# A hybrid decoder trunk on one core: gate products inside the first norm, weights handed over at stage borders, attention projection columns regrouped, tables loaded one stage earlier

**Profiler page.** One profiled execution on the slowest core, in us unless ns is written; L12 is line 12 of the kernel. 1 busy time (PEld: TensorE's weight loads), 2 busy tenths in 40 slices (PEclk: granted clock), 3 DMA queues, 4 the chain that ended last, 5 costly groups with the idle time before them and its releaser, 6 DMA issues. The chain is left out here.

```text
span 3984.0 us, 52142 instructions
## 1 busy us (share of the span) xinstructions
PE 3487.5 (88%) x18285; PEld 2867.8 (72%) x18285; DVE 1916.3 (48%) x3316; ACT 1149.0 (29%) x2081; POOL 955.0 (24%) x918
## 2 busy tenths in 40 slices
PE   5988989986889999999799866885898699999998
PEld 4666766664789999888677723543366599999786
DVE  3244551223745545354445565899223655454343
ACT  3222222222511111233322144673353411111232
POOL 0000000001344444333111131121333244443332
PEclk6989999996989999999899666896898899999999
DMA  2111101101511111355221014363434311111454
GB/s 68 41 33 33 33 17 43 38 12 55 170 48 46 44 46 45 92 156 158 80 76 48 19 41 146 129 219 109 144 91 140 116 48 42 47 42 39 140 167 136
DMA packets 153898, 318.42 MB, mean 80 GB/s; under 512 B 22825, under 2 KB 73050, under 8 KB 153710
## 3 DMA queue, kind: packets, MB, share of 16 engines
q1 hardware_dynamic: 130414, 261.23, 21.0%
q0 software_dynamic: 16384, 44.06, 3.4%
q10 hardware_dynamic: 6912, 10.77, 0.9%
HBM read 287.49 MB, written 28.47 MB: 79 GB/s over the span
## 5 line engine op out<-in xcount | busy, mean ns | idle before, releaser
L57 PE MATMUL f_ps<-h,f_w 128*128 128x384 f32 (+1 forms) x2112 | 690.7, 327 | 22.9 <-POOL f_w L1309 22.9
L58 PE MATMUL f_ps<-h,f_w 128*128 128x384 f32 (+1 forms) x2112 | 688.4, 326 | 0.0
L59 PE MATMUL f_ps<-h,f_w 128*128 128x384 f32 (+1 forms) x2112 | 686.5, 325 | 0.0
L57 PEld LDWEIGHTS f_ps<-h,f_w 128*128 128x128 f32 x2112 | 398.2, 189 | 23.2 <-POOL f_w L1309 23.2
L58 PEld LDWEIGHTS f_ps<-h,f_w 128*128 128x128 f32 x2112 | 399.5, 189 | 0.0
L59 PEld LDWEIGHTS f_ps<-h,f_w 128*128 128x128 f32 x2112 | 398.6, 189 | 0.0
L1307 POOL TENSOR_TENSOR f_w<-f_w,f_one 128x1024 fp32r<-128x1024 f32 x88 | 210.7, 2395 | 572.6 <-PE f_ps L59 563.7
L413 DVE TENSOR_TENSOR d_w<-d_w 128x1024 fp32r<-128x1024 f32 x132 | 195.5, 1482 | 308.5 <-ACT d_w L352 307.6
L57 PE MATMUL d_psy<-d_w,d_l 128*128 128x512 f32 x792 | 311.4, 393 | 15.0 <-DVE d_w L413 15.0
L58 PE MATMUL d_psy<-d_w,d_l 128*128 128x512 f32 x792 | 310.5, 392 | 0.0
L59 PE MATMUL d_psy<-d_w,d_l 128*128 128x512 f32 x792 | 310.4, 392 | 0.0
(11 more groups left out here) (455 smaller groups left out, 6283.4 us busy)
## 6 DMA issues: line engine op xcount, KB each, us to landing
d_w<-in_w_down SPq DMA_DIRECT2D x132, 512.0 KB, 3.6
f_w<-in_w_up SPq DMA_DIRECT2D x88, 512.0 KB, 3.6
r_w<-in_w_rec SPq DMA_DIRECT2D x16, 1024.0 KB, 5.8
a_ring<-in_pool_ck POOLq DMA_DIRECT2D x64, 256.0 KB, 4.8
a_ring<-in_pool_ck SPq DMA_DIRECT2D x64, 256.0 KB, 4.5
a_ring<-in_pool_cv SPq DMA_DIRECT2D x64, 256.0 KB, 4.5
a_ring<-in_pool_cv POOLq DMA_DIRECT2D x64, 256.0 KB, 4.7
r_w<-in_w_out_rec SPq DMA_DIRECT2D x24, 512.0 KB, 3.7
```

What stands on the lines that cost most here:

```text
L57: pe.matmul(out, lhs[0], rhs[0], start=first, stop=False)
L58: pe.matmul(out, lhs[0], rhs[1], start=False, stop=False)
L59: return pe.matmul(out, lhs[1], rhs[0], start=False, stop=last)
```

**Old kernel.**

| | us |
|---|---|
| median of 3 runs | 3982.97 |
| lowest, highest | 3980.81, 3984.17 |
| the profiled execution | 3985.69 |
| its span | 3984.0 |

**Reference program.**

```
# layer 0, mixer: hgrn2 and mLSTM from one projection; its last 8 columns are gates
qa, fa, ia, ga, qb, kb, vb, ob, gt = split_cols(h @ w_in, REC_COLS)
gt = gt.reshape(B_, T, 2, H_B) + b_gates
ig, lf = gt[:, :, 0], jax.nn.log_sigmoid(gt[:, :, 1])
# ... recurrences along the rows, then y @ w_out, sandwich norm
# each layer then: gated ConvFFN
ug, uv = jnp.split(h @ w_up, 2, axis=-1)       # 1024 -> 2 x 2816
y = (silu(causal_conv3(ug)) * uv) @ w_down     # 2816 -> 1024
# layer 1, mixer: differential attention and indexed sparse attention
qc, kc, vc, qd, kd, vd, qi, ki, wi = split_cols(h @ w_in, ATT_COLS)
# ATT_COLS = 512, 512, 512, 512, 128, 128, 256, 64, 4; all but vc, vd, wi are rotated
```

**Change tried.** Five parts.

1. **Gates.** The gate products move into `norm_rows`. The weights are laid out with 36 columns (4 input gates in columns 0 to 3, 4 forget gates in 32 to 35, zeros between) and are the stationary side; the tokens are streamed, 384 or 304 at a time, so that the result already has gates as rows. DVE zeroes the tile, SP waits for that and loads the eight columns by two strided DMAs, behind x tile 0 and the gain and ahead of the identity matrix. The 8-column products, the 18 transposes and their copies in `gate_rows` go.
2. **First up weights.** `project_add_norm` of stage r, at its step `s == STEPS`, loads the first two half blocks of up weights, and POOL splits them behind its last split of activations. `ffn_up` begins with them in place.
3. **First down weights.** POOL in `ffn_up` splits the first down-weight tile, and stage d begins with it (`E0 = 1`: ACT and DVE skip step 0).
4. **Attention projection.** Groups 4 and 5, once 512 and 68 columns, are 324 (kd, vd, ki, w_i) and 256 columns (the four qi heads). The store of ki, the `w_i` scaling and a 64-column copy move from group 5 to group 4; the transposes of an item go from 3 and 1 to 2 and 2.
5. **Tables.** The 37 table loads move from SP's start in the attention to its start in `att_project`, and the waits for them in the attention go.

The diff, cut to its core:

```diff
 def norm_rows(...)
+        wg = sb("wg", [P, KD, GF + H])            # GF = 32
...
             for m in range(NT):
                 if m == 1:
                     sp.dma_start(gn[:], gain).then_inc(gain_in, 16)
+                    sp.wait_ge(wg_zero, 1)
+                        sp.dma_start(wg[:, :, 0:H], w_gates[:, :, 0:H]).then_inc(wg_in, 16)
+                        sp.dma_start(wg[:, :, GF:GF + H], w_gates[:, :, H:2 * H]).then_inc(wg_in, 16)
                     for dst, src in consts:
...
+            def gate_products(c):
+                t0, tw = CH[c]
+                if c == 0:
+                    pe.wait_ge(wg_in, 32)
+                pe.wait_ge(h_done, TG * (c + 1))
+                for k in range(KD):
+                    mm = pe.matmul(gates[:, c, 0:tw], wg[:, k, :], h_t[:, k, t0:t0 + tw], start=(k == 0), stop=(k == KD - 1))
+                mm.then_inc(gates_done, 1)
...
+                if m % TG == 0 and m:
+                    gate_products(m // TG - 1)
+            gate_products(NT // TG - 1)
 def gate_rows(...)
+            for t0, tw in CH:
+                nc.scalar.activation(fr[:, t0:t0 + tw], gates[GF:GF + H, c, 0:tw], ACT.Identity,
+                                     bias=bg[:, 1:2]).then_inc(f_out, 1)
...
+                link(nc.vector.tensor_scalar(ir[:, t0:t0 + tw], gates[0:H, c, 0:tw], bg[:, 0:1], None, ALU.add))
+def split_first(nc, pool, first, loaded, high, split):
+    w2, w_sb, _ = first
+    pool.wait_ge(loaded, 16)
+    nc.gpsimd.tensor_copy(w2[:, 0, :], w_sb[:]).then_inc(high, 1)
+    pool.wait_ge(high, 1)
+    nc.gpsimd.tensor_tensor(w2[:, 1, :], w_sb[:], w2[:, 0, :].bitcast(F32), ALU.subtract).then_inc(split, 1)
+    pool.wait_ge(split, 1)
 def project_add_norm(..., first=None, up=None)
             for s in range(2, END):
+                if up and s == STEPS:
+                    sp.dma_start(up_w[:], up_dram[0:P, :]).then_inc(up_in, 16)
+                    sp.wait_ge(up_split, 1)
+                    sp.dma_start(up_w[:], up_dram[P:2 * P, :]).then_inc(up_in, 16)
...
+            if up:                                # POOL, behind all its steps
+                for two in range(2):
+                    pool.wait_ge(up_in, 16 * (two + 1))
+                    nc.gpsimd.tensor_copy(up_w2[:, two, 0], up_w[:]).then_inc(up_high, 1)
+                    pool.wait_ge(up_high, two + 1)
+                    nc.gpsimd.tensor_tensor(up_w2[:, two, 1], up_w[:], up_w2[:, two, 0].bitcast(F32),
+                                            ALU.subtract).then_inc(up_split, 1)
 def att_project(...)
+            for dst, src in tables:
+                sp.dma_start(dst, src).then_inc(tables_in, 16)
...
-            return 512 if g < 5 else 68
+            return {4: 324, 5: 256}.get(g, 512)
...
-                if g == 5:
-                    link(nc.vector.tensor_scalar(w_i[0:r, m, :], x[:, 64:68], H ** -0.5, None, ALU.mult))
-                    link(nc.vector.tensor_copy(x[:, 64:P], x[:, 0:64]))
+                if g == 4:
+                    link(nc.vector.tensor_scalar(w_i[0:r, m, :], x[:, 320:324], H ** -0.5, None, ALU.mult))
+                    link(nc.vector.tensor_copy(x[:, 320:384], x[:, 256:320]))
 attention
-            for j in range(4):
-                for h in range(H):
-                    for c in range(2):
-                        r0, r1 = 32 * j + 8 * h + 4 * c, 32 * j + 4 * h
-                        sp.dma_start(sel_c[r0:r0 + 4], a["sel"][r1:r1 + 4]).then_inc(sel_in, 16)
-            for q in range(4):
-                sp.dma_start(sel_back[32 * q:32 * q + 32], a["sel_back"]).then_inc(sel_in, 16)
-            sp.dma_start(neg_new[96:P], a["neg_rows"]).then_inc(sel_in, 16)
...
-            dve.wait_ge(sel_in, 16 * SELS)
```

More of the change, by code:

```diff
@@ L88, with norm_rows @@
 TG = 3
-def norm_rows(nc, tag, const, consts, x_in, gain, h_t):
+GF = 32
+def norm_rows(nc, tag, const, consts, x_in, gain, h_t, w_gates, gates):
     ident = const["ident"]
@@ L132, in _ @@
                     sp.dma_start(gn[:], gain).then_inc(gain_in, 16)
+                    sp.wait_ge(wg_zero, 1)
+                    with nc.allow_non_contiguous_dma(reason="eight gate columns"):
+                        sp.dma_start(wg[:, :, 0:H], w_gates[:, :, 0:H]).then_inc(wg_in, 16)
+                        sp.dma_start(wg[:, :, GF:GF + H], w_gates[:, :, H:2 * H]).then_inc(wg_in, 16)
                     for dst, src in consts:
@@ L218, in project_add_norm @@
         STEPS = NG * kb
-        w_sb = sb("w", [P, 2, D])
+        w_sb = [sb(f"w{i}", [P, D]) for i in range(2 - (1 if first else 0))] + ([first[1]] if first else [])
         w2 = sb("w2", [P, depth, 2, D], F32R)
@@ L470, in level_width, with gate_rows @@
     return (NT - 1) * P if b >= 16 else (TP if b >= 4 else T)
[L473 removed]
+def gate_rows(nc, const, consts, gates, b_gates, m0, lb_logits, rows, cols, lb, one_lb, m_out):
     ident = const["ident"]
@@ L523, in _ @@
         def _(sp):
-            for dst, src in ((wg[:], w_gates), (bg[:], b_gates.partition_broadcast(P)), (m0s[:], m0), (lg[:], lb_logits)):
+            for dst, src in ((m0s[:], m0), (lg[:], lb_logits)):
                 sp.dma_start(dst, src).then_inc(loaded, 16)
+            with nc.allow_non_contiguous_dma(reason="eight gate biases"):
+                sp.dma_start(bg[:], b_gates.rearrange("(two h) -> h two", two=2)).then_inc(loaded, 16)
             for dst, src in consts:
@@ L1216, with ffn_up @@
 GW = TP + 2 + DB * (DT + 2)
-def ffn_up(nc, tag, h2, a_t, w_up, conv, conv_state, conv_out):
+def ffn_up(nc, tag, h2, a_t, w_up, conv, conv_state, conv_out, w_sb, w2, first):
     with ExitStack() as ctx:
@@ L1278, in one @@
                     for c, (t0, tw) in enumerate(CH):
-                        if c == 0:
-                            pe.wait_ge(split_done, 2 * j + two + 1)
+                        if c == 0 and not first:
+                            pe.wait_ge(split_done, 2 * j + two - 1)
                         if not first:
@@ L1407, with att_project @@
 KL = LAST
-def att_project(nc, const, consts, h_t, w_att, w_att_i, q_all, kc_t, v_c, kd_t, v_d, qi_t, ki_t, w_i, outs):
+def att_project(nc, const, consts, tables, h_t, w_att, w_att_i, q_all, kc_t, v_c, kd_t, v_d, qi_t, ki_t, w_i, outs):
     ident = const["ident"]
@@ L1484, in cols, with w_from, w_count @@
         def cols(g):
-            return 512 if g < 5 else 68
+            return {4: 324, 5: 256}.get(g, 512)
+        def w_from(g, k):
+            if g < 4:
+                return [(0, w_att[g, :, k, :])]
+            if g == 4:
+                return [(0, w_att[4, :, k, 0:256]), (256, w_att_i[:, k, :])]
+            return [(0, w_att[4, :, k, 256:512])]
+        def w_count(q):
+            return 16 * sum(len(w_from(*divmod(x, KD))) for x in range(q % NS, q + 1, NS))
         @block.gpsimd
@@ L1653 @@
 SW = 512 + KL
-SELS = 8 * H + 5
 PAD = -3e38
@@ L2691, in attention_mixer @@
             tiles, consts = const_tiles(rt, ["rope"])
-            att_project(nc, dict(const, **tiles), consts, h_t, a["w_att"], a["w_att_i"], q_all, kc_t, v_c, kd_t, v_d, qi_t, ki_t, w_i,
+            att_project(nc, dict(const, **tiles), consts, tables, h_t, a["w_att"], a["w_att_i"], q_all, kc_t, v_c, kd_t, v_d, qi_t, ki_t, w_i,
                         (a["kc"], a["vc"], a["kd"], a["vd"], a["ki"]))
```

181 lines of the change are left out of this document (91 added, 90 removed).

**Forecast.** TensorE, busy 88% of the span, was taken as the bound, standing still at stage borders. Terms -10 - 16 - 6.4 - 31 - 4.0 = -67.4 from 3985.7 gave 3918.3, 3916 on the median's scale; range 3900 to 3942.

**Outcome.** Run time went down by 1.6%.

| | before | changed |
|---|---|---|
| median, us | 3983.57 (3980.81 to 3984.29, 4 runs) | 3923.07 (3915.53 to 3925.41, 4 runs) |
| ratio | | 0.9844, 95% interval 0.9832 to 0.9856 |
| span of the profiled execution | 3984.0 | 3920.0 |

What follows compares the result with a forecast made beforehand.

Steps and rivals of the forecast that it cites:

- Gates: -10: Norm and gate block: gate products moved into the norm start the scan earlier, 10 us saved (from -17 to about +3).
- I take 3: Start of the norm: delay by the `wg` load of 16-byte runs, 3 us, between 1.2 and 8.
- Up weights: -16: Both borders into the up stage: TensorE starts with the block, 8.4 us at each, 16 us saved for both.
- Down weights: -6.4: Both borders into the down stage: TensorE waits only for POOL, 3.4 us less at each, 6.4 us saved.
- Projection: -31: Attention projection, groups 4 and 5: 104.6 us become 73.7 with columns 324 and 256, if TensorE's clock holds.
- Stalls between groups of 5 as before: Attention projection: stalls between groups stay 5 us, plus 2 us for a clock that comes back late.
- Tables: -4.0: Attention start: TensorE's standstill of 5.20 us falls to 1.21, 4.0 us saved (0 to 7.8).
- Clock: Attention projection: group 5 stays at the low clock, saving 50 us instead of 67, time 3933; chance 0.2.
- Dear gate products: Norm: 36 columns no cheaper, low clock throughout, load 8 us; gates worth nothing or cost 3, 3926 to 3929; chance 0.12.
- Contention: Tails before the up stages: DVE waits out POOL's operations, losing 15 of up weights' 16 us, 3931; chance 0.06.
- Short runs: Norm: `wg` load holds up identity and x tiles, time 3983 and above; loss or no change, chance 0.05.
- Nothing at the borders: Stage borders: a later wait takes the place of each one removed, 22 us less saved, 3938; chance 0.04.

Runs made afterwards that it cites:

- the version with one load: Changed kernel with the gate weights loaded in one DMA and spread to the 36 columns by two DVE copies: 3920.40 us, ratio 0.9839.
- the kernel with wide products: Kernel before, with group 5 of the attention projection streaming 256 columns of which 68 are used: 3969.99 us, ratio 0.9959.
- The two runs that took it away: Changed kernel with up weights loaded and split in the up stage again: 3934.16 us; changed kernel with them split ahead of the tail: 3925.68 us.
- both undoing runs: Changed kernel with first up weights split in the up stage again: 3934.16 us; with first down weights split in the down stage again: 3929.63 us.

**Why the prediction was right.**

**The forecast of the whole,** 3916 in 3900 to 3942, holds with 3923. It is the likeliest case that came true, with errors of both signs inside it: the gates gave 5 us more than forecast at their stage, the projection 8 less. That these two offset each other in part is luck, and the total was 7 us short.

**Gates: -10, measured -14.9** at the recurrent stage's start and 12 in the median. The mechanism was right; three sizes were off. "I take 3" for the delay by the load was 1.9 (first transpose 11.1 against 9.3; 1.0 to 2.0 over nine profiles with this load), and it is the load's form that costs it, as the version with one load shows. The delay reaches TensorE through x tile 1 and ACT; the identity matrix, which the prediction names too, has landed by 6.0. The Trainium skill ("DMA: Bandwidth & Descriptors", Specifications: 512 bytes for full rate) points the same way, but the delay stayed far below the 13.6 worked out from it. "I take 7.1" for a chunk was 5.9, 6.8 and 4.3, at granted clocks of 0.91, 0.79 and 1.00.

And the transposes got shorter: TensorE spends 12.0 us on them instead of 15.8 (11.5 to 13.4 in the eleven profiles with early gates, 15.6 to 15.9 in the three without). The forecast left them alone; why they do is open. Of the 14.9 the next stage may give something back: its first eight products take 8.3 us instead of 7.1, and the granted clock of its first 8 us is 0.64 instead of 0.79. The recurrence took 872.0 to 873.0 us in ten of eleven profiles with early gates and 869.9 to 871.9 in the three without. But the 871.9 is the kernel with wide products, whose gates are late and whose first eight products take 8.0 at 0.69, so it is not shown that the early gates cause this.

**Up weights: -16, measured -14.4.** "I take 0.4" for the meeting of POOL and DVE was 1.05 in the first tail and 1.7 in the second, one cast in each. The two runs that took it away show it is that. By the Trainium skill ("SBUF — State Buffer", SBUF: two separate sides), VectorE and GpSimd hold their shared port exclusively for a whole instruction, VectorE where its operation has two inputs from SBUF or runs in a two-port mode. The trace agrees where an operation of VectorE with two inputs met another: it took 3.25 us in place of 1.23 and ended 1.1 behind POOL's of 3.20. The forecast's worst case by that rule, all four operations waited out, didn't come. POOL's first split (1054.19 to 1059.6) ran while TensorE still had products; its second cast met an idle DVE; beside its last operation the one that reads TensorE's results (L516) took the 1.21 us that it takes alone, and only the cast waited.

**Down weights: -6.4, measured -7.4**, 9 in the median. As forecast, TensorE's first wait is for POOL now.

**Projection: -31, measured -22.9.** The mechanism was right and its crucial condition, the clock, held: 1.00 in both groups. What was mis-sized is "Stalls between groups of 5 as before, 2 us for a clock that comes back late": the border from group 4 to 5 costs 10.2 us over what its items take (21.2 for the three steps around it, against 4.4 + 3.3 + 3.3), where it cost 2.9 before (19.2 against 5.8 + 5.25 + 5.25). DVE splits 8 x 256 columns there instead of 8 x 68, and TensorE stands 6.8 us instead of 3.9. The low clock around the border (0.64) costs something only now: before, group 5 ran at 0.50 anyway. The items were a little longer too, 4.4 and 3.3 us where 4.25 and 3.15 were taken, 2.6 us over both groups.

The border from group 2 to 3 grew as well: TensorE stood 2.24 us there in all eleven profiles with the new groups, not 1.19 as before. The item behind it took 9.6 us against 7.0 in eight of them, where the 4 us behind the standstill were granted 0.57 to 0.65, and 8.0 in three, where they were granted 1.00. Why this border grew is open. Last, the base of the sum, 104.6, counts more than the 103.0 that lie between ACT's copies of the last item of group 3 and of group 5 (2174.31 and 2277.27).

**Tables: -4.0.** The pause of TensorE went from 5.20 to 1.21, which is the 4.0. The stage's mean over profiles gives 3.9.

**The rivals.** Clock: out, by the stretches at 1.00. Dear gate products: half of it came true. With 36 columns on the stationary side eight products took 5.9 and 6.8 us, no less than the 5.1 to 7.1 of full ones in the earlier trace rows; what did not come was the low level throughout and a load of 8 us. Contention: there, at a fifth of its price (2.8 of 15 us). Short runs: there, at 1.9 us. Nothing at the borders: out by both undoing runs.

Undone one by one, gates, up weights, groups, tables and down weights cost 12.8, 12.5, 18.2, 2.3 and 7.9 us over 3921.7, the mean of the changed kernel's medians: 54 of 62. The rest is within the scatter of the medians.

**What to carry to other kernels.**

Where a stage leaves an engine idle at its border, hand it the next stage's first operands; but look at which of the other engines' operations each split will meet, since moving POOL's work 12 to 16 us ahead turned a loss of 1 to 2 us in a layer into one of 5 to 6. Before thin matrix products are called cheap, read their stretch's granted clock: a stream of 68 columns ran at half the clock for 40 us, and making it wider without any use for the columns paid. When a kernel's medians scatter by as much as an edit is worth, a ledger of stage lengths over several profiles still tells it.

**What was not expected of the hardware.**

More columns made the same number of products faster: 0.12 us each at 256 columns and granted clock 1.00, 0.21 at 68 columns and 0.50, with TensorE recorded as busy nearly all the time in both (10.6 of 11 us and 37.7 of 39). The same standstill of 2.24 us at a group's border was followed by 4 us at a granted clock of 0.57 to 0.65 in eight profiles and of 1.00 in three, so a standstill's length alone does not tell what it costs. And a DMA's issue on SP's queue got slower behind loads of short runs: the identity matrix's took 1.13 us instead of 0.43.
